# Attention scores over all 128 rows, with the queries kept twice over zeros

## The edit

Each query buffer is doubled in size: it holds, for each half s, all 128 rows, with the queries in the rows of half s and zeros in the other 64 rows. The score matmuls then take all 128 rows of keys and queries, where before each took 64. The zeros are written once by GpSimd, in the first buffer during the front stage (it lies in memory that is free by then), in the second after the last transpose of the front stage. The loads of queries put each half in its place: four loads of 64 rows for a group where there were two of 128. The first transpose of the MLP's input waits for the scores that read the first buffer.

```diff
     PT = [at("PT%d" % i, [128, 2, 512]) for i in range(NPT)]
-    qT = [at("qT%d" % i, [128, 2, 4, 128]) for i in range(2)]
+    qTb = at("qTb", [128, 2, 2, 4, 128])
...
     xre = at("xre", [128, 1024], F32)
+    qTa = at("qTa", [128, 2, 2, 4, 128], where=cur[0] + 4096)
+    qT = [qTa, qTb]
...
         if n == group_first[gi]:
             freed(pe, ("KV", 2 * (g + 1)))
-            pe.wait_ge(S["ql%d" % (gi % 2)], 32 * (gi // 2 + 1))
+            pe.wait_ge(S["ql%d" % (gi % 2)], 64 * (gi // 2 + 1))
         for t in range(2):
 
             half = m == g and t == 1
             for s in range(2):
                 out = bank[2 + 2 * sl + s][:, 256:384] if half else bank[2 + 2 * sl + s][:, t * 256:(t + 1) * 256]
                 out = out if half else out.rearrange("p (a n) -> p a n", a=2)
-                rhs = qT[gi % 2][64 * s:64 * s + 64, 1, h, :] if half else qT[gi % 2][64 * s:64 * s + 64, :, h, :]
-                ins = pe.matmul(out, lhsT=kTt(h, 2 * m + t)[64 * s:64 * s + 64, :], rhs=rhs,
+                rhs = qT[gi % 2][:, s, 1, h, :] if half else qT[gi % 2][:, s, :, h, :]
+                ins = pe.matmul(out, lhsT=kTt(h, 2 * m + t), rhs=rhs,
                                 start=t == 0, stop=m < g, skip_group_check=True)
...
+            elif kind == "XB" and o == 4:
+                pool.wait_ge(S["gst"], 32)
+                done(pool, ("O", 0))
+                pool.memset(qTa[:, :, :, :, :], 0.0).then_inc(S["qpad"], 1)
+            elif kind == "QL" and o == 1:
+                pool.wait_ge(S["xn"], NT + 1)
+                done(pool, ("T", NT))
+                pool.memset(qTb[:, :, :, :, :], 0.0).then_inc(S["qpad"], 1)
...
             elif kind == "QL":
                 gi, g = o, GSEQ[o]
-                if gi == 0:
-                    sp.wait_ge(S["xn"], NT + 1)
-                    done(sp, ("T", NT))
+                if gi < 2:
+                    sp.wait_ge(S["qpad"], gi + 1)
                 if gi >= 2:
                     sp.wait_ge(S["sc"], group_last[gi - 2] + 1)
                 for ti in range(2):
                     t = 2 * g + ti + 1
                     sp.wait_ge(S["qst%d" % (t % 2)], 16 * ((t - 1) // 2 + 1))
-                    sp.dma_start(out=qT[gi % 2][:, ti, :, :].rearrange("p h n -> p (h n)"), in_=qs[t - 1]).then_inc(
-                        S["ql%d" % (gi % 2)], 16)
+                    for s in range(2):
+                        sp.dma_start(out=qT[gi % 2][64 * s:64 * s + 64, s, ti, :, :].rearrange("p h n -> p (h n)"),
+                                     in_=qs[t - 1][64 * s:64 * s + 64, :]).then_inc(S["ql%d" % (gi % 2)], 16)
...
                 i = FFN_POS[o]
                 gp, q = i // 4, i % 4
+                if i == 0:
+                    sp.wait_ge(S["sc"], group_last[NG - 2] + 1)
```

More of the change, by code:

```diff
@@ L435 @@
        "oln", "ors", "oc", "vaug", "kst0", "kst1", "vst0", "vst1", "qst0", "qst1", "gcs0", "gcs1", "eD"]
-    + ["ql0", "ql1", "gl0", "gl1", "gl2", "gl3", "glz"]
[1 row of a table added]
     + ["wbn", "wag", "wsum", "wln", "wr", "wy", "xr0", "xr1", "x1st0", "x1st1"]
```

## The computation

```python
s1 = jnp.einsum('bqhd,bkhd->bhqk', q[..., :DIFF_DH], k[..., :DIFF_DH]) * scale
s2 = jnp.einsum('bqhd,bkhd->bhqk', q[..., DIFF_DH:], k[..., DIFF_DH:]) * scale
mask = (k_pos[None, :] // CHUNK) <= (q_pos[:, None] // CHUNK)
bias = jnp.where(mask[None], -slopes[:, None, None] * dist[None], -jnp.inf)
p = jax.nn.softmax(s1 + bias, axis=-1) - lam * jax.nn.softmax(s2 + bias, axis=-1)
return jnp.einsum('bhqk,bkhv->bqhv', p, v.astype(jnp.float32))
```

## Baseline

| | before |
|---|---|
| median of 3 runs | 2225.51 us |
| profiled execution: span of the slowest core | 2224.2 us |
| spans of the 8 cores | 2210.3 to 2224.2 us |
| PE busy | 2097.1 us (94%) |
| ACT busy | 1184.3 us (53%) |
| DVE busy | 1017.3 us (46%) |
| score matmuls (L1002) | 2176, 214.9 us busy, mean 276 ns |
| value matmuls (L958) | 4224, 340.6 us busy, mean 224 ns |
| exponentials (L1031) | 544, 568.1 us busy, mean 1086 ns |
| share of PE in the chain that ended last | 86% |

### One profiled run, no edit

The page is one execution under the profiler, slowest core; times in us unless marked ns, Lnnn a source line. Parts: engine busy times, 40 slices in busy tenths (PEclk is TensorE's granted clock), DMA queues, the critical chain, the costliest instruction groups (busy, mean ns, idle before and its releaser), DMA issues.

```text
span 2224.2 us, 45438 instructions; the slowest of 8 cores (2210.3 to 2224.2 us)
## 1 busy us (share of the span) xinstructions
PE 2097.1 (94%) x16801; PEld 1133.7 (51%) x16801; DVE 1017.3 (46%) x1959; ACT 1184.3 (53%) x2217; POOL 213.2 (10%) x297
## 2 busy tenths in 40 slices
PE   3999999999899999999897789999999999999998
PEld 1565665665556656656454434444444444444444
DVE  2555555555556665664645343333333333333332
ACT  2566666565788889878687622323232323233222
POOL 2222222222101111110000000000000000000000
PEclk8999999999999999999899889999999999999999
DMA  9522222221535556542274742312131223121301
GB/s 283 144 86 82 96 89 88 87 96 63 96 91 106 96 115 115 105 94 62 72 162 102 147 104 63 86 48 86 48 86 48 85 48 86 48 86 48 81 22 58
DMA packets 139141, 200.58 MB, mean 90 GB/s; under 512 B 77281, under 2 KB 98098, under 8 KB 138034
## 3 DMA queue, kind: packets, MB, share of 16 engines
q1 hardware_dynamic: 98082, 162.02, 23.6%
q0 software_dynamic: 40848, 35.66, 11.7%
HBM read 164.28 MB, written 60.49 MB: 101 GB/s over the span
## 4 chain that ended last, share of the span: by engine, by line
PE 86%; DMA 5%; DVE 3%; ACT 2%; issue 2%; SPq 1%; POOL 0%; DVEq 0%; ACTq 0%; POOLq 0%
PE ps L984 21%; PE ps L971 20%; PE ps L756 13%; PE ps L958 10%; PE ps L1002 6%; PE ps L873 5%; PE ps L747 3%; DMA s_wst<-win 2%; ACT s_PT L1031 1%; PE ps L907 1%; PE ps L736 1%; PE ps L1007 1%; PE ps L774 1%; DMA s_fT<-s_fxn 1%; DMA s_oc<-gsc 1%
## 5 line engine op out<-in xcount | busy, mean ns | idle before, releaser
L1031 ACT ACTIVATE s_PT<-ps,s_k_btab 128x1024 bf16<-128x1024 f32 (+1 forms) x544 | 568.1, 1086 | 122.5 <-PE ps L1002 98.8
L971 PE MATMUL ps<-s_fT,s_Wup 128*128 128x512 bf16 (+1 forms) x2304 | 456.9, 360 | 3.2 <-ACT s_rst L1187 1.4
L984 PE MATMUL ps<-s_Wdn,s_upT 128*128 128x512 bf16 (+1 forms) x2112 | 457.3, 379 | 0.0
L958 PE MATMUL ps<-s_KV,s_PT 128*128 128x130 bf16 x4224 | 340.6, 224 | 21.9 <-DVE s_accS L1482 18.0
L756 PE MATMUL ps<-s_Win,s_hT 128*128 128x512 bf16 (+1 forms) x1320 | 320.2, 386 | 16.9 <-POOL s_Win L1591 16.9
L971 PEld LDWEIGHTS ps<-s_fT,s_Wup 128*128 128x128 bf16 x2304 | 209.6, 98 | 247.4 <-issue 7.5
L984 PEld LDWEIGHTS ps<-s_Wdn,s_upT 128*128 128x128 bf16 (+1 forms) x2112 | 207.3, 98 | 248.2
L958 PEld LDWEIGHTS ps<-s_KV,s_PT 128*128 128x128 bf16 x4224 | 251.2, 99 | 127.1 <-issue 121.6
L1187 ACT ACTIVATE s_rst<-ps 128x512 f32<-128x512 f32 (+1 forms) x288 | 158.6, 555 | 294.4 <-PE ps L971 290.2
L1538 DVE TENSOR_TENSOR s_upT<-s_rst 128x512 bf16<-128x512 f32 (+1 forms) x288 | 182.8, 640 | 251.7 <-ACT s_rst L1187 250.7
L1002 PE MATMUL ps<-s_qT,s_KV 64*128 64x256 bf16 (+1 forms) x2176 | 214.9, 276 | 16.7 <-ACT s_PT L1031 14.2
(11 more groups left out here) (181 smaller groups left out, 1909.0 us busy)
## 6 DMA issues: line engine op xcount, KB each, us to landing
s_xin<-xp SPq DMA_DIRECT2D x32, 512.0 KB, 3.3
s_x1r<-x1s SPq DMA_DIRECT2D x32, 512.0 KB, 5.2
s_xres<-x1s SPq DMA_DIRECT2D x32, 512.0 KB, 5.0
yp<-s_yf SPq DMA_DIRECT2D x32, 512.0 KB, 2.9
s_wst<-win SPq DMA_DIRECT2D x5, 2048.0 KB, 24.1
s_xre<-xp SPq DMA_DIRECT2D x19, 512.0 KB, 3.9
x1s<-s_xre SPq DMA_DIRECT2D x19, 512.0 KB, 3.4
kp<-s_kf SPq DMA_DIRECT2D x32, 256.0 KB, 2.7
```

Source lines behind the costliest of these rows:

```text
L958: ins = pe.matmul(bank[6 + qt][:, s * VW:(s + 1) * VW], lhsT=pt[:, s, q0:q0 + 128], rhs=Vat(h, 2 * m + t), start=m == 0 and t == 0 and s == 0,
L971: ins = pe.matmul(bank[b][:, 0:ntk], lhsT=Wup[:, kc, c_ * 128:(c_ + 1) * 128], rhs=fT[gp % 2][:, kc, 0:ntk], start=kc == 0, stop=kc == 7, ...
L984: ins = pe.matmul(bank[b][0:nt, :], lhsT=upT[:, c_, kk * 128:kk * 128 + nt], rhs=Wdn[c_ // 8][:, c_ % 8, n * 512:(n + 1) * 512], start=c_ ...
L1031: act.activation(out=PT[n % NPT][:, :, 0:w], in_=ps[:, 2 + 2 * sl:4 + 2 * sl, 0:w], func=AF.Exp, bias=C["btab"][:, bi:bi + 1])._wait_ge(S[ ...
```

## Measured

Run time stayed within half a per cent, up by 0.31%.

| | before | after |
|---|---|---|
| median of the timed runs (8 each) | 2225.11 us | 2231.61 us |
| ratio of the undisturbed runs, 95% interval | | 1.0031 (1.0020 to 1.0042) |
| span of the profiled execution, slowest core | 2224.2 us | 2229.7 us |
| spans of the 8 cores | 2210.3 to 2224.2 us | 2213.4 to 2229.7 us |
| score matmuls, busy (sum of their groups) | 214.9 us | 325.6 us |

The change costs 6.5 us, 0.3%: small, but the interval of the ratio lies above 1. The score matmuls are busy 111 us longer in the tables, yet the kernel is only 6.5 us longer.

What follows compares the result with a forecast made beforehand. TensorE was taken to bound the attention stage. Steps +5 us, diagonal steps about -3, half clock perhaps +4, zero fill 1 to 3, less some us from a lifted clock: about +2 us, 2228 us, range 2202 to 2264.

Steps and rivals of the forecast that it cites:

- TensorE bounds the attention stage: Attention stage, roughly 544 to 1284 us: TensorE busy 98% against ScalarE's 89% between 860 and 960 us.
- The halves run side by side: Score matmuls before: two row halves run at once, so their 512 columns need about 0.21 us of the 0.32.
- A seam of 0.10 us on entry and 0.11 us on exit: Around half-height scores, TensorE loses 0.10 us after value matmuls and 0.11 us before the next ones; full height removes both.
- +0.01 us a step: Full-clock attention step: 0.46 + 0.43 = 0.89 us after against 0.88 before; +5 us over 544 steps.
- The diagonal steps cost less: The 64 diagonal attention steps, with 768 columns, give back about 3 us.
- Stretches at half clock lose 0.1 us a step, 4 us in all: Attention steps at half clock lose more, about 0.1 us each, perhaps 4 us.
- The zero fill of the second buffer: GpSimd's fill stands between the last transposes and that buffer's query loads, costing 1 to 3 us once.
- The clock could lift in the thin stretch: From 1160 to 1260 us, clock 0.88 and TensorE 74% busy: filling idle seams could lift it and return some us.
- The strongest way to the slow side: Values-to-scores entry loss stays: 0.10 us more a step, 54 us in all, about 2280 us; slower given 0.13.
- both seams go: With four full-height score matmuls in turn, the entry and exit losses of 0.10 and 0.11 us vanish in each step.
- a sum of +2 us: Whole kernel: all forecast terms together, about +2 us, no measurable change; within 2% given 0.81.

## Review

### Why the prediction was right, and where its sum fell short

What was forecast: no change beyond 2% either way, 2228 us; the range of 2202 to 2264 us held the 2231.61 us (2225.11 us before). The forecast called the change not measurable; it is measurable, +6.5 us, ratio 1.0031 (1.0020 to 1.0042).

**The main cause.** The change gives up running the two half-height matmuls side by side and gets back the seams between half-height and full-height matmuls; the two are nearly equal. A step paid 0.33 us (scores to values) and 0.56 us (values to scores); now it pays 0.44 and 0.46 us, in sum about 0.01 us more. These are medians over every such pair of neighbours in one core's trace from 630 to 1050 us:

| TensorE goes from, to | before | after | times (before) |
|---|---|---|---|
| scores, values | 0.33 us | 0.44 us | 264 |
| values, scores | 0.56 us | 0.46 us | 156 |
| output projection, scores | 0.53 us | 0.43 us | 104 |
| sample values (128x64 tile), scores | 0.56 us | 0.56 us | 25 |
| diagonal scores, mask correction | 0.27 us | 0.33 us | 37 |

The runs put prices on both sides. With both halves' matmuls sent through the same 64 rows, so that they lose the side-by-side run but keep the seams, the kernel took 2326.8 us. That is 103 us over the kernel before (2223.7 us beside it), which is what running side by side was worth, and about 95 us over the changed kernel (2231.6 us), which is what the seams cost together with a somewhat lower granted clock in that run. The two prices nearly cancel. With the matmuls alone put back to half height, in the new buffers and with all the new loads, the time was that of before, ratio 1.0004 (0.9995 to 1.0014), so nothing else in the change carries it.

**Point by point.**

- *TensorE bounds the attention stage.* Right for its dense part, and only partly behind the last sample values. The changed kernel with its score matmuls issued twice took 177 us more, although an exponential took as long as before (1088 against 1084 ns): ScalarE only waited longer. Had TensorE bounded every step, the same sum would have come to 227 us.
- *The halves run side by side, 512 columns' time for 1024.* Right. With the half-height matmuls of the kernel before issued twice, the four more added 0.21 us to a step, not 0.43 us. The Trainium skill, page "TensorE: Matmul & The Clock Gate", Part 3 on packing small matmuls, says that matmuls in different row groups run concurrently; the trace agrees.
- *A seam of 0.10 us on entry and 0.11 us on exit.* Right, and both go with full height. What is lost on entry can be seen in the weight loads, below. The Trainium skill, page "TensorEngine Tiling (Array Packing)", Key Properties, says that changing the tiling mode (and not merely the tile) drains TensorE; the trace agrees, and its number is these 0.10 and 0.11 us.
- *+0.01 us a step.* Right: 1.254 to 1.265 us a step from 660 to 960 us, on all cores. The diagonal steps cost less, as forecast: 0.06 us on exit where others cost 0.11 us.
- *Stretches at half clock lose 0.1 us a step, 4 us in all.* The price of a step was too small, the sum was not. At half clock such a step costs 0.2 us more (the medians stand in the last section), but only 13 of the 544 steps start there after the change (19 before, means of the eight cores): under 3 us.
- *The zero fill of the second buffer delays its query loads by 1 to 3 us, once.* Right for the wait, wrong for the sum. TensorE waits 1.8 to 2.5 us for that buffer's loads on seven of the eight cores, 0.8 us on the eighth, and before it didn't wait there on any. From the first score of the first group to that of the second it is 6.5 us where it was 5.1 us (means of the eight cores). One step further on, the two kernels are level again (7.9 and 8.0 us), since before TensorE had waited there for a VectorE copy, and that wait is gone. Core 0 before, then core 0 after:

```profile
552.51 0.50 PE L958 MATMUL ps<-s_KV,s_PT 128*128 128x130 bf16 x6 [1.88 <-DVE s_accS L1482]
...
548.56 0.60 PE L1004 MATMUL ps<-s_qTb,s_KV 128*128 128x256 bf16 x4 [1.92 <-DMA s_qTb<-qs]
```

- *The clock could lift in the thin stretch.* It did: 0.91 before and 0.93 after from 1160 to 1260 us, mean of the eight cores. From the first to the last score TensorE ran at half clock for 39 us where it had for 49 us (means of the eight cores). It didn't make the thin part shorter: behind the last sample values the stage grew by 2.6 us.
- *The strongest way to the slow side, that the entry seam is not one of tile height and stays (2280 us).* It went, in all but one kind of neighbour: 0.56 to 0.46 us behind the prompt's value matmuls.

**The step that fell short.** It was "both seams go", taken for all 544 steps. Where the scores stand next to the sample streams' value matmuls, which use a tile of 128 rows by 64 columns, the seam stays, since full height is as foreign to that tile as half height was. The changed kernel's weight loads show it (start us, length us, line, and idle time before them; L1004 scores, L960 the prompt's values, L909 sample values, L875 output projection):

```profile
765.14 0.37 PEld L1004 LDWEIGHTS ps<-s_qTb,s_KV 128*128 128x128 bf16 x4
...
766.06 0.36 PEld L909 LDWEIGHTS ps<-s_vsb,s_psb 128*64 128x64 bf16 x4
766.62 0.33 PEld L1004 LDWEIGHTS ps<-s_qTb,s_KV 128*128 128x128 bf16 x4 [0.20 <-issue]
767.16 0.36 PEld L909 LDWEIGHTS ps<-s_vsb,s_psb 128*64 128x64 bf16 x4 [0.21 <-issue]
767.72 0.11 PEld L875 LDWEIGHTS ps<-s_Wout,s_oT 128*128 128x128 bf16 x2 [0.20 <-issue]
```

and its matmuls of the same stretch:

```profile
765.19 0.60 PE L1004 MATMUL ps<-s_qTb,s_KV 128*128 128x256 bf16 x4
765.63 0.50 PE L960 MATMUL ps<-s_KV,s_PT 128*128 128x130 bf16 x6
766.06 0.63 PE L909 MATMUL ps<-s_vsb,s_psb 128*64 128x258 bf16 x4
766.62 0.61 PE L1004 MATMUL ps<-s_qTb,s_KV 128*128 128x256 bf16 x4
767.16 0.63 PE L909 MATMUL ps<-s_vsb,s_psb 128*64 128x258 bf16 x4
```

The score weights at 765.14 are loaded 0.05 us ahead of their matmul at 765.19, while the matmuls before them still run. Those at 766.62 start with their matmul, after 0.20 us in which nothing was loaded, and these scores hold TensorE 0.54 us, not 0.44 us, since a 128x64 tile follows. The kernel with half-height matmuls in the new buffers shows 0.32 us for scores in the same place:

```profile
766.24 0.63 PE L909 MATMUL ps<-s_vsb,s_psb 128*64 128x258 bf16 x4
766.80 0.39 PE L1004 MATMUL ps<-s_qTb,s_KV 64*128 64x256 bf16 x4
767.12 0.63 PE L909 MATMUL ps<-s_vsb,s_psb 128*64 128x258 bf16 x4
```

There are 32 such groups of four. The 25 of them that go straight to scores save nothing on entry, about 2.5 us against the forecast. That fits the stretch that holds them, the only one with sample values, which grew by 3.6 us.

A second part comes from waits. On six of the eight cores both traces hold every matmul, in the same order, so that the starts can be compared one by one from 540 to 1290 us. Per core, the way from a group of scores to what follows it, 544 times, costs 58.8 us more in sum. The way from whatever stands ahead to the scores, again 544 times, gives back 45.3 us, and the rest of the stage 9.7 us: +3.8 us in all. Of those 544 entries, 493 give back 0.096 us each and the 25 behind sample values 0.0 us. At the other 26, nearly all of them starts at which TensorE waited, before or after, nothing is given back either: they cost 2.1 us more, most of it the wait for the second buffer's loads. So about 50 of the 544 entries save nothing, where the forecast took 0.10 us for each: some 5 us that a sum of +2 us left out. What makes up the 2.7 us between this +3.8 us, from one execution of each kernel, and the +6.5 us of the medians stays open.

**What doubling taught about adding up steps.** In two kernels every group of score matmuls was issued twice: at full height in the changed one, in half-height pairs in the one before. A step's price over 544 steps gave 227 us for the first and 111 us for the second; 177 and 86 us came, 78% each. Behind the last sample values, where TensorE is busy only 74 to 76% of a window, about 60% of the added time arrived. In the 239 steps of the dense stretch (660 to 960 us before) about nine tenths arrived, 0.38 us a step at full height and 0.19 us in pairs. Sums of this kind are near the mark there and too high for a whole stage.

### What to carry to other kernels

Half-height matmuls run in pairs save half their column time but pay a seam that doesn't grow with the columns, each time TensorE changes to another tile shape and back: here 0.21 us for a group, as much as 512 columns cost. A group of four with 256 columns each breaks even with zero padding to full height; one with fewer columns per visit should gain from padding, one with more (or several pairs in one visit) from staying in pairs. These are estimates from the two prices. Look for every other tile shape in the stream before counting seams as saved.

### What the runs showed of the hardware

- The seam shows in the distance from one group's start to the next, 0.56 against 0.46 us, and in weight loads that start together with their matmul; the matmuls' busy time counts neither.
- It isn't peculiar to row halves. A tile of 128 rows by 64 columns has it too: value matmuls hold TensorE 0.55 us before it and 0.46 us before a full tile, and scores at full height 0.54 us before it where 0.44 us is usual.
- At half clock (1.2 GHz) the columns cost double and the seam about the same, so pairs are the better choice there. Medians of the eight cores inside half-clock stretches of the attention stage: scores to values 0.54 us before and 0.85 us after (0.33 and 0.44 us at full clock), values to scores 0.98 and 0.87 us (0.56 and 0.46), output projection to scores 0.99 and 0.85 us (0.53 and 0.43). Full height costs such a step 0.2 us more, where it costs 0.01 us at full clock.
- Zeros in half the rows cost no time: a full-height matmul whose queries are half zeros takes 0.11 us for 256 columns, the pace that the value matmuls have with all rows in use (0.46 us for 1040 columns).
